# A hybrid decoder step on one core: the S5 branch's powers of its transition from ScalarE sines instead of a VectorE doubling, and small preparations moved to GpSimd

## The diff under test

The powers are no longer multiplied up. VectorE multiplies the angle in turns by a table of 41 multiples (`steps`: 8k for k < 32 and j for j <= 8, made on GpSimd), takes off the whole turns, and ScalarE makes sine and cosine of the 1312 phases (`phase_turns`, `phases`). GpSimd makes the decays r^0..r^8 (`mag`) and r^8, adds the signs to the output matrices, makes `ah0` in both layers and clears `bbar`. VectorE multiplies sines and cosines by the decays (`step_powers`), and the first `w_lo` that layer 0 makes after the norm (chunk 3, the last of `uc`) is made before `bbar`. `turns` is gone.

```diff
@@ gpsimd
+            chain(pool.memset(steps[:, 0:1], 0.0))
+            w = 1
+            while w < NP:
+                chain(pool.tensor_scalar(steps[:, w:2 * w], steps[:, 0:w], float(w), None, ALU.add))
+                w *= 2
...
             pool.wait_ge(x_loaded[1], 16)
             load_layer(0)
...
+            pool.memset(bbar[:, :, :, :], 0.0).then_inc(bbar_clear, 1)
+            pool.wait_ge(decays_done, 1)
+            chain(pool.memset(mag[:, :, 0], 1.0))
+            chain(pool.tensor_copy(mag[:, :, 1], sp[:, R_R]))
+            w = 1
+            while w < LC:
+                top = mag[:, :, w:w + 1].to_broadcast([P, DEPTH * NST, w])
+                chain(pool.tensor_tensor(mag[:, :, w + 1:2 * w + 1], mag[:, :, 1:w + 1], top, ALU.mult))
+                w *= 2
+            pool.tensor_copy(sp[:, R_R8], mag[:, :, LC]).then_inc(decay_powers, 1)
...
                 pool.wait_ge(layer_loaded, 32 * (l + 1))
+                for k in ("c_re", "c_im"):
+                    c = mat(k, 512).rearrange("p (s g h) -> p s g h", g=2, h=HG)
+                    chain(pool.tensor_tensor(c[:, :, 0], c[:, :, 0], c[:, :, 1], ALU.add))
+                    pool.tensor_scalar(c[:, :, 1], c[:, :, 0], -1.0, None, ALU.mult).then_inc(c_ready, 1)
...
                     pool.wait_ge(x_ready, 16 * l)
+                    pool.memset(bbar[:, :, :, :], 0.0).then_inc(bbar_clear, 1)
                     load_ln(l)
+                pool.wait_ge(power_ready, 1)
...
+                chain(pool.tensor_tensor(ah0[:, 0], h0r, ar, ALU.mult))
...
+                pool.tensor_tensor(ah0[:, 1], ah0[:, 1], ah_t[:, :, :], ALU.add).then_inc(ah0_ready, 1)
                 pool.wait_ge(k_ready, l + 1)
@@ scalar
+            def phases(m):
+
+                if m == 1:
+                    act.wait_ge(phase_ready, 1)
+                    act.activation(E[:, 1], phase[:, :, 0:NP], ACT.Sin, scale=-6.283185)
+                    chain(act.activation(up[:, 1], phase[:, :, NP:], ACT.Sin, scale=-6.283185))
+                if m == 2:
+                    chain(act.activation(phase, phase, ACT.Sin, scale=-3.1415925))
+                if m == 3:
+                    chain(act.activation(phase, phase, ACT.Square))
+                    act.activation(up[:, 0], phase[:, :, NP:], ACT.Copy, scale=-2.0, bias=1.0).then_inc(phase_act, 1)
+                    act.activation(E[:, 0], phase[:, :, 0:NP], ACT.Copy, scale=-2.0, bias=1.0).then_inc(phase_act, 1)
...
                 for m in range(KB):
                     split(l, m + 2)
+                    if l == 0 and m:
+                        phases(m)
                     act.activation(uc[:, m], evac(("uc", l, m), P, T).rearrange("p (c s) -> p s c", s=LC), ACT.Copy)\
                         .then_inc(a_free, 1)
@@ vector
-                a = [up[:, c] for c in range(2)]
...
-                dve.sem_inc(power_ready, 1)
-
-            def turns(between):
...
+                split(0, 3)
+
+            def phase_turns():
+
+                f = row(R_X)
+                chain(dve.tensor_scalar(f, row(R_N), 0.15915494309189535, None, ALU.mult))
+                dve.wait_ge(steps_ready, 1)
+                full = [P, DEPTH * NST, NP + LC + 1]
+                chain(dve.tensor_tensor(phase, f.unsqueeze(2).to_broadcast(full), steps[:, :].unsqueeze(1).to_broadcast(full), ALU.mult))
+                chain(dve.tensor_scalar(turns_n, phase, 12582912.0, None, ALU.add))
+                dve.scalar_tensor_tensor(phase, turns_n, -12582912.0, phase, ALU.add, ALU.subtract).then_inc(phase_ready, 1)
+
+            def step_powers():
+
+                dve.wait_ge(decay_powers, 1)
+                dve.wait_ge(phase_act, 1)
+                chain(dve.tensor_tensor(up[:, 0], up[:, 0], mag, ALU.mult))
+                dve.tensor_tensor(up[:, 1], up[:, 1], mag, ALU.mult).then_inc(power_ready, 1)
+                dve.wait_ge(power_ready, 1)
...
                 if l == 0:
+                    phase_turns()
                     more_constants()
...
-                chain(dve.memset(bbar[:, :, :, :], 0.0))
...
+                dve.wait_ge(bbar_clear, l + 1)
...
-                chain(dve.tensor_tensor(ah0[:, 0], h0r, ar, ALU.mult))
...
                 split(l, 5)
+                if l == 0:
+                    step_powers()
...
+                        dve.wait_ge(phase_act, 2)
+                    dve.wait_ge(c_ready, 2 * (l + 1))
...
+                        dve.wait_ge(ah0_ready, l + 1)
...
                     if s == 2 and l == 0:
-                        turns(lambda w: None)
                         router_low()
```

More of the change, by code:

```diff
@@ L279, in build @@
         eps = sb("eps", [P, 1])
+        steps = sb("steps", [P, NP + LC + 1])
         warm = sb("warm", [P, 3])
@@ L440, in build @@
         lru_a, lru_d = tiles(accf, 0), tiles(accf, KB * T)
+        n_ph = DEPTH * NST * (NP + LC + 1)
+        phase, turns_n = (cpow[:, c, :, :].rearrange("p s n -> p (s n)")[:, 512:512 + n_ph].rearrange("p (n j) -> p n j", j=NP + LC + 1)
+                          for c in range(2))
+        mag = sx[:, 0, :, :].rearrange("p s n -> p (s n)")[:, 0:DEPTH * NST * (LC + 1)].rearrange("p (n j) -> p n j", j=LC + 1)
         def sm(name, l, i=0, n=1, t=None):
@@ L479, in build @@
         decays_done = sem("decays_done")
+        steps_ready, phase_ready, phase_act = sem("steps_ready"), sem("phase_ready"), sem("phase_act")
+        decay_powers, c_ready, ah0_ready, bbar_clear = (sem(v) for v in ("decay_powers", "c_ready", "ah0_ready", "bbar_clear"))
         consts_done = sem("consts_done")
@@ L682, in _ @@
                 pool.memset(revidx[:, e:e + 1], float(NEXP - e)).then_inc(const_ready, 1)
+            chain(pool.memset(steps[:, 0:1], 0.0))
[3 more added lines that the diff above has]
+                w *= 2
+            chain(pool.tensor_copy(steps[:, NP:NP + LC + 1], steps[:, 0:LC + 1]))
+            pool.tensor_scalar(steps[:, 0:NP], steps[:, 0:NP], float(LC), None, ALU.mult).then_inc(steps_ready, 1)
             pool.wait_ge(x_loaded[1], 16)
@@ L710, in _ @@
                     pool.wait_ge(x_ready, 16 * l)
+                    pool.memset(bbar[:, :, :, :], 0.0).then_inc(bbar_clear, 1)
                     load_ln(l)
+                pool.wait_ge(power_ready, 1)
+                h0r, h0i = (mat(k, 128).rearrange("p (s b) -> p s b", b=NSEQ) for k in ("h0_re", "h0_im"))
+                ar, ai = (up[:, c, l * NST:l * NST + NST, LC:LC + 1].to_broadcast([P, NST, NSEQ]) for c in range(2))
+                chain(pool.tensor_tensor(ah0[:, 0], h0r, ar, ALU.mult))
+                chain(pool.tensor_tensor(ah_t[:, :, :], h0i, ai, ALU.mult))
+                chain(pool.tensor_tensor(ah0[:, 0], ah0[:, 0], ah_t[:, :, :], ALU.subtract))
+                chain(pool.tensor_tensor(ah0[:, 1], h0r, ai, ALU.mult))
+                chain(pool.tensor_tensor(ah_t[:, :, :], h0i, ar, ALU.mult))
+                pool.tensor_tensor(ah0[:, 1], ah0[:, 1], ah_t[:, :, :], ALU.add).then_inc(ah0_ready, 1)
                 pool.wait_ge(k_ready, l + 1)
@@ L1247, in more_constants @@
                 chain(dve.tensor_tensor(row(R_CI), row(R_CI), row(R_T), ALU.mult))
-                a = [up[:, c] for c in range(2)]
[L1250 to L1263, removed]
-                    chain(dve.tensor_tensor(a[0][:, :, hi], a[0][:, :, hi], tw, ALU.subtract))
-                    chain(dve.tensor_tensor(a[1][:, :, hi], a[0][:, :, lo], wi, ALU.mult))
-                    chain(dve.tensor_tensor(tw, a[1][:, :, lo], wr, ALU.mult))
-                    chain(dve.tensor_tensor(a[1][:, :, hi], a[1][:, :, hi], tw, ALU.add))
-                    w *= 2
```

46 lines of the change are left out of this document (removed).

## What the kernel has to compute

```python
lam = lax.complex(lam_re, lam_im); dt = jnp.exp(log_dt)[:, None]
a_bar = jnp.exp(lam * dt)
b_bar = ((a_bar - 1.0) / lam)[:, :, None] * lax.complex(b_re, b_im)
bu = jnp.einsum('gph,ntgh->ntgp', b_bar, ug)
bu = bu.at[:, 0].add(a_bar * lax.complex(h0_re, h0_im))
_, xs = lax.associative_scan(_linear_combine, (a_seq, bu), axis=1)
y = jnp.einsum('ghp,ntgp->ntgh', c_mat, xs).real + d * u
```

## The kernel as it stood

| | |
|---|---|
| median of 3 runs | 1411.43 us (1410.66 to 1412.85) |
| the profiled execution | 1413.68 us, its span 1411.9 us |
| busy, share of the span | PE 91%, PEld 88%, DVE 70%, ACT 48%, POOL 5% |
| instructions in the profile | PE 8926, DVE 1312, ACT 782, POOL 117 |
| granted TensorE clock, mean | 0.953 of full speed |

### Profiler output for the unedited kernel

How to read it: one execution, slowest core, us unless ns; L and a number is a source line. 1 busy time by engine, 2 the same in 40 slices (tenths; PEclk the granted TensorE clock), 3 DMA queues, 4 the chain that set the end, 5 groups by cost and what they waited for, 6 DMA issues and landing times.

```text
span 1411.9 us, 22559 instructions
## 1 busy us (share of the span) xinstructions
PE 1283.2 (91%) x8926; PEld 1246.3 (88%) x8926; DVE 990.1 (70%) x1312; ACT 679.6 (48%) x782; POOL 64.1 (5%) x117
## 2 busy tenths in 40 slices
PE   4785789999999999879788999999999999999995
PEld 3774788999999999879688899999999999999995
DVE  6799862366655555578986236667988888898886
ACT  4255122344544244335532234456676767765763
POOL 2000400100100000000030010000000000000000
PEclk9898789999999999999898999989999999999998
DMA  6320492544645345223258254455987997987891
GB/s 221 109 90 31 113 189 72 154 144 151 224 147 185 117 149 183 87 81 133 76 114 187 68 154 149 144 211 210 337 324 280 337 338 267 348 339 287 319 331 48
DMA packets 47468, 262.78 MB, mean 186 GB/s; under 512 B 6049, under 2 KB 6625, under 8 KB 34833
## 3 DMA queue, kind: packets, MB, share of 16 engines
q1 hardware_dynamic: 42048, 243.55, 49.3%
q0 software_dynamic: 4752, 15.37, 5.9%
q10 hardware_dynamic: 576, 2.62, 0.5%
HBM read 255.89 MB, written 5.62 MB: 185 GB/s over the span
## 4 chain that ended last, share of the span: by engine, by line
PE 67%; DVE 21%; issue 7%; ACT 3%; DMA 2%; DVEq 0%; ACTq 0%; POOLq 0%
PE bank L1921 21%; PE bank L1922 19%; PE bank L1923 19%; DVE w_lo L1133 3%; DVE mw_lo L1139 2%; ACT mw_hi L798 1%; PE bank L2174 1%; PE bank L1912 1%; DMA raw<-w_in_in 1%; DVE x L1815 1%; PE bank L2043 1%; PE s_bank L2043 1%; DVE cross L1370 1%; DVE cross L1375 1%; ACT w_hi L791 1%
## 5 line engine op out<-in xcount | busy, mean ns | idle before, releaser
L1139 DVE TENSOR_TENSOR mw_lo<-mraw,mw_hi 128x2816 fp32r<-128x2816 f32 x96 | 295.9, 3089 | 41.1 <-ACT mw_hi L798 40.6
L1921 PE MATMUL bank<-hn_hi,w_hi 128*128 128x320 f32 x656 | 220.2, 336 | 52.5 <-DVE w_lo L1133 40.7
L798 ACT ACTIVATE mw_hi<-mraw 128x2816 fp32r<-128x2816 f32 x96 | 245.7, 2559 | 17.9 <-PE bank L1923 16.5
L1922 PE MATMUL bank<-hn_lo,w_hi 128*128 128x320 f32 x656 | 212.2, 324 | 0.0
L1923 PE MATMUL bank<-hn_hi,w_lo 128*128 128x320 f32 x656 | 211.5, 322 | 0.0
L1133 DVE TENSOR_TENSOR w_lo<-raw,w_hi 128x1024 fp32r<-128x1024 f32 x128 | 154.6, 1224 | 53.4 <-ACT w_hi L791 50.1
L1921 PEld LDWEIGHTS bank<-hn_hi,w_hi 128*128 128x128 f32 x656 | 131.6, 201 | 60.4 <-DVE w_lo L1133 45.0
L1921 PE MATMUL bank<-mw_hi,x_hi 128*128 128x352 f32 x512 | 168.3, 329 | 4.8 <-DVE x_lo L1756 3.0
L791 ACT ACTIVATE w_hi<-raw 128x1024 fp32r<-128x1024 f32 x128 | 132.8, 1052 | 68.1 <-PE bank L1923 48.5
L1923 PE MATMUL bank<-mw_hi,x_lo 128*128 128x352 f32 x512 | 165.3, 323 | 0.0
L1922 PE MATMUL bank<-mw_lo,x_hi 128*128 128x352 f32 x512 | 164.9, 322 | 0.0
(11 more groups left out here) (455 smaller groups left out, 2785.8 us busy)
## 6 DMA issues: line engine op xcount, KB each, us to landing
mraw<-w_moe_in SPq DMA_DIRECT2D x96, 1408.0 KB, 7.9
raw<-w_in_in SPq DMA_DIRECT2D x88, 512.0 KB, 4.0
uraw<-w_gu_in SPq DMA_DIRECT2D x44, 512.0 KB, 3.8
raw<-w_br_in SPq DMA_DIRECT2D x24, 512.0 KB, 3.8
uraw<-w_dn_in SPq DMA_DIRECT2D x16, 704.0 KB, 4.0
raw<-w_wo_in SPq DMA_DIRECT2D x16, 512.0 KB, 3.8
toep<-k_scratch POOLq DMA_DIRECT2D x16, 256.0 KB, 11.3
pl<-pl_in POOLq DMA_DIRECT2D x2, 1840.0 KB, 8.4
```

Source lines behind the costliest of these rows:

```text
L798: act.activation(mw_hi[c % MSPLIT][:, :], mraw[slot][:, :], ACT.Copy).then_inc(hi_ready, 1)
L1139: dve.tensor_tensor(mw_lo[c % MSPLIT][:, :], mraw[c % MRAW][:, :], mw_hi[c % MSPLIT][:, :].bitcast(F32), ALU.subtract).then_inc(lo_ready, 1)
L1921: pe.matmul(out, w_h[k], x_h[k], start=start and k == 0, stop=False)
L1922: pe.matmul(out, w_h[k], x_l[k], start=False, stop=False)
```

## On the chip

The edit saved 1.7% of the run time.

The changed kernel takes 1387.77 us (median of 4 runs, 1387.47 to 1388.07), the kernel before beside it 1411.82: a ratio of 0.983, with a 95% interval of 0.981 to 0.985. The profiled execution took 1387.86 us. The prediction was 1387.

The account below looks back on a forecast made before the run. TensorE was taken to wait for VectorE at two places in layer 0's mixer; 9.0 - 1.0 + 16.8 = 24.8 us off the 1411.43 median gives 1386.6, said as 1387, own range 1383 to 1391, whole range 1381.5 to 1394.

Parts of the forecast that it names:

- The second stretch: Layer 0, end of `cpow` to TensorE's first steady gate: without `turns` 16.8 us less, bounds 14 and 18.
- The first stretch: Layer 0, norm's end to `bnst`: 10.7 us removed from VectorE and a new order start `va` 9.0 us earlier.
- GpSimd's contention: Layer 0's norm: GpSimd's signs and masks slow VectorE by 1.0 us, between 0 and about 3.1.
- norm operations above 0.5 us: Sign of a wrong forecast: VectorE operations of the norm longer than 0.5 us.
- the rival that GpSimd stops VectorE: GpSimd's reading operations go first in both layers; about 5 us less gain, 1391.6 to 1392; chance 0.13.
- ScalarE at 0: Layer 0, between `uc` copies: five or six added ScalarE passes cost 0, hidden under `bbar` and two `w_lo`.
- `ah0` at 0: GpSimd's six products, beside `bpow` in layer 0 and in layer 1's norm: 0 taken, 2.5 us at most.
- Layer 1 at 0: Layer 1 loses 4.5 us of VectorE work, but VectorE already waits 3.79 us at `bnst`: gain 0.
- only the second stretch pays: Rival: late ScalarE passes slip the `w_hi` of chunks 4 and 5, first gain lost; 1394.6 us; chance 0.15.
- the load that sets the end: Rival: a 16.74 us weight load at 177.57, fixed by traffic, absorbs both gains; 1411 us; chance 0.04.
- GpSimd's queue: Rival: `ah0` products delay the `kp` write and `drive` loads, so TensorE's S5 products wait; slower; chance 0.03.
- start like layer 1: Rival: layer 0 from norm's end to `bnst` matches layer 1's 28.17 us, gaining 13.0 for 8.0; 1381.6; chance 0.10.

Follow-up runs that it names:

- turns_back: The changed kernel with VectorE computing the chunk-phase powers in `turns` again, behind the second `cpow`; 1406.2 us.
- place: The changed kernel with its new tile `steps` laid over memory used only later, so all other tiles keep their old addresses; 1390.9 us.
- order_only: The kernel before with only chunk 3's `w_lo` moved ahead of `bbar`, no work moved to other engines; 1407.8 us, ratio 0.9969.
- signs_later: The changed kernel with GpSimd's signs on the output matrices moved out of the norm, behind the step powers and ahead of `ah0`; 1390.3 us.
- best2: The changed kernel with chunks 3 and 4's `w_lo` ahead of `bbar`, signs behind the step powers, initial states after the second `cpow`; 1384.9 us.
- sine_more: The changed kernel with ScalarE's first sine pass (1024 columns) made five times over, same values; 1390.0 us.

## Looking back

### Why the prediction was right

*What bounds the kernel.* As read: two places where TensorE stood for VectorE, independent of each other (turns_back moves the one and leaves the other).

*The second stretch*, 16.8 us read from layer 1: 17.2 in the first trace, 16.3 and 16.5 in the two repeats, 15.8 to 16.7 by turns_back.

*The first stretch*, 9.0 less 1.0: `va` starts 7.83 earlier (46.20 for 54.03). Added work as costed: phase operations 4.1 for 4.2, step powers 1.0 for 1.0. The size was right, its place in the account less so: the removed 10.7 us and the moved `w_lo` were one sum, and the runs show that the `w_lo`'s place is the greater part.

*From `va` to `bnst`* the prediction took the length as it was. It went from 16.94 to 17.99, so the gain at `bnst` is 6.78, and the 62 to 63 that the prediction gave for `bnst` was missed by 1.2. place gives 0.3 of that to the addresses; the rest stays open, and since order_only and place both have 17.68, most of it comes with the one trace of before and not with the change.

*GpSimd's contention*, 1.0 taken, 0 to 3.1 as bounds: 1.31, and signs_later shows that the signs are its cause, by themselves and by pushing the masks on. A sign of being wrong that the prediction named, norm operations above 0.5 us, did come (0.92 and 0.69); as worded it would not have told the two kernels apart, since `squares` takes 0.54 to 0.55 without GpSimd too. The loss was 1.3 us beside 3.7 us of GpSimd's work (23.04 to 26.7; the 1.2 ahead of it ran beside the reciprocal), so the rival that GpSimd stops VectorE, the second in the list, though the prediction calls it the third, is too dear. The Trainium skill ("SBUF — State Buffer", Who interferes with whom) counts the ports that the two engines share as an exclusive lock, for which a VectorE instruction with two SBUF inputs and a GpSimd instruction that reads SBUF contend; that whoever is first holds it for its whole instruction it says of VectorE's two-port modes. In best2 GpSimd was first at 111.63 and kept its 0.43, and VectorE's product of 64 columns took 0.41 for 0.23, so the trace agrees. The same section exempts VectorE's instructions with one input, and the trace agrees: the reciprocal took 2.15 in best2's layer 1 with signs beside it, as without.

*ScalarE at 0* and *`ah0` at 0*: right. The first result was at 42.57, wanted at 47.20 (41.7 and 46.1 predicted), a sine cost what a copy does (1.09 and 1.08 for 1024 columns), and sine_more used up that slack without moving `bnst`. The six operations of `ah0` took 1.3 to 1.5 us each, longer than the 0.41 assumed, and lengthened VectorE's way to `bnst` by about 0.65, inside the 2.76 of cover (from `bpow`'s start to the wait at `bnst` 61.43 - 48.18 = 13.25, before 66.07 - 53.46 = 12.61).

*Layer 1 at 0*: from its norm's reciprocal to the gate 155.46 before, 155.4 to 156.6 after.

*The sum.* The two stretches gave 6.8 and 17.2, together 24.0 for the 24.8 forecast, and the medians differ by 24.05. The forecast had the first 1.2 too high and, by the first trace, the second 0.4 too low; that the two misses partly offset each other is luck. The range was not the sum of its bounds: 18.9 to 28 us give 1383.4 to 1392.5, not 1383 to 1391.

Of the rivals, that only the second stretch pays fell with `bnst`, and the load that sets the end with the first trace: the chain no longer holds it. GpSimd's queue was no limit: `ah0` was done at 56.6, long before `kp` was written (120.93). Layer 0 did not start like layer 1: from the norm's end to `bnst` 32.89 us, for 28.17; best2 has 30.54.

### What to carry to other kernels

Before moving work off an engine that another one waits for, look at what stands in its queue ahead of the one result that is waited for: putting that result first gave about two thirds of this stretch without moving anything. When work goes to an engine that shares memory with the first, choose where it runs by what the first does there (a one-input operation, an idle stretch, or a place with cover), and check every layer, since an edit that clears one norm can push other work into the next. A second layer that lacks the work is a good price list: it gave the larger part of the gain to within about a microsecond.

### What the runs showed of the hardware that was not expected

- GpSimd's product of 128 columns takes 0.43 us alone (at 114.05 in best2) and 1.29 to 1.46 between VectorE's two-input operations, most of which grow from 1.22 to 1.33 or 1.48.
- ScalarE's sines, squares, copies and roundings ran in turn with no table load between them (from 31.9 to 52.1, between two loads of 1.28).
- The granted clock fell to 0.50 behind waits of 4.38, 5.89 and 9.82 us of TensorE, and stayed at 1.00 behind 1.84.
- The same products of 256 columns ran 12 in 1.36 to 1.37 us in before's trace, 1.41 to 1.42 in runs with the same addresses, and 1.43 to 1.44 with the tiles 192 bytes further. What makes the first differ from the second is open.
